# Sink attention on one core: the F32 product of exponentials and values, made as three products of rounded parts

## The chip, the cores and the metric

The kernel runs on one core of a Trainium2 chip. The metric is the device time of one execution in microseconds (us). A core has TensorE (PE in the profile; its weight loads are PEld), VectorE (DVE), ScalarE (ACT), GpSimd (POOL) and SyncE (SP, which here only issues DMAs). Each engine works through its own list of instructions in order and waits on semaphores that the others raise.

## The reference: one sink attention among many stages

The whole program is one block of two mixers (sink attention beside differential attention, then gated linear attention), a second block with three branches, and a mixture of experts, all in F32. The change concerns the sink attention alone: 8 query heads in 2 groups that share keys and values, head width 64, 1024 tokens in a grid and 256 tokens of context. A block of 128 queries sees its own block of keys, the neighbouring one on each side and the whole context; a learned sink column takes part in the softmax and has no value.

```python
def sink_attention(qg, k, v, sink, valid):
    s = jnp.einsum('bqhgd,bkhd->bhgqk', qg, k).astype(jnp.float32) * ATTN_SCALE
    if valid is not None:
        s = jnp.where(valid, s, NEG_INF)
    sink_col = jnp.broadcast_to(sink.astype(jnp.float32).reshape(1, A_KV_HEADS, A_GROUP, 1, 1),
                                s.shape[:-1] + (1,))
    p = jax.nn.softmax(jnp.concatenate([s, sink_col], axis=-1), axis=-1)[..., :-1]
    return jnp.einsum('bhgqk,bkhd->bqhgd', p, v.astype(jnp.float32))
...
        kb = lax.dynamic_slice_in_dim(kp, start, band, axis=1)
        vb = lax.dynamic_slice_in_dim(vp, start, band, axis=1)
...
        return sink_attention(qb, jnp.concatenate([kb, kc], axis=1),
                              jnp.concatenate([vb, vc], axis=1), sink, valid)
```

## The kernel before

`wide_attention_phase` is called twice: with `sink` true for this stage, and for the forgetting attention of the second block (`fox` in the code). What follows is the sink stage.

The work is cut into 20 units, u0 to u19: ten query blocks of 128 tokens for each of the two groups, the four heads of the group side by side in 512 columns. A unit has as many key blocks as its queries see: 4 in u0 and u10, 5 in u1 to u6 and u11 to u16, 4 in u7 and u17, 2 (the context alone) in u8, u9, u18 and u19; 84 in all.

A unit is worked on in two ways. Two units ahead, TensorE makes its scores once with queries as rows (`pre`, L2084, in "pieces": a piece of the band and one of the context for each head, or the context alone in u8, u9, u18, u19), and DVE takes the maximum of each row (`reduce`, L1950). The pieces pass through three PSUM buffers, so that a fourth piece waits for the maximum of the first. `combine` (L1958 to L1970) turns the maxima into rows that are added to the scores, and ACT takes the exponential of the sink on the way (`sinks`, L1914). Then, in the unit itself, for each key block:

- TensorE makes the scores again with keys as rows, in two matmuls and a third for a mask (`scores_t`, L2108 to L2116), into one of two PSUM buffers;
- ACT takes the exponential (`exps`, L1894) into one of three buffers `probs_t`;
- TensorE multiplies by the values (`pv`, L2130) and adds up in PSUM. The values stand beside 64 columns of ones, so that the sum of the exponentials comes out in the lower half of the product. This product is in F32; the profile shows an F32 product as two matmuls. The scores are in F32R, a rounded F32, which is one matmul.

`add_sinks` (L2122) opens each unit's sum with the sink. When a unit is done, ACT takes the logarithm of the sum and the exponential of its negative (`root`, L1902 and L1904), DVE multiplies the output by that and by a gate (`output`, L1986 and L1989), and GpSimd issues two stores (L1882). The order on each engine is written out by hand: TensorE issues the scores of block b + 1 ahead of the product of block b; ACT does `root` of the unit before right behind the first exponential of a unit, and the copy of transposed rows (`copy_rows`, L1918) behind the second; DVE does two maxima, then `output` of the unit before, then the rest of the maxima.

```python
                for b in range(B):
                    exps(n, b)
                    if b == 0 and n >= 1:
                        root(n - 1)
                    if b == min(1, B - 1) and n + 1 < NU:
                        copy_rows(n + 1)
```

Of the kernel before, what the change touches and what calls it, by code (L numbers as in the profile page):

```python
# [1701 lines left out]
def wide_attention_phase(nc, E, NT, units, keys, values, sink, consts, into=None, ahead=(), early={}):  # L1702
# [6 lines left out]
    with ExitStack() as ctx:  # L1709
# [6 lines left out]
        NPC = max(pc for u in units for _, pc, _, _, _ in u.pieces) + 1  # L1716
        qs, q2 = (sb(n, [P, QS, 512], F32R) for n in ("q_stack", "q_rows"))
        kh, kl = (sb(n, [P, CS, NTP], F32R) for n in ("k_hi", "k_lo"))
        v1 = sb("v_ones", [P, VS, 2, NB, P])
        pT, rl = sb("probs_t", [P, 3, 512]), sb("recip", [P, 2, 512])  # L1720
        if sink:
            vraw, out = sb("v_raw", [P, NT]), sb("o_t", [64, 3, 512])
        else:
            vhead, vtail = E.X[:, 0:4, C0:C0 + 256], sb("v_raw_tail", [P, NT - T])
            fout = [E.X[:, 4 + 2 * i:6 + 2 * i, C0:C0 + 256] for i in range(2)]
            o_hi, ahead_in = sem("o_hi_ready"), sem("next_loaded")
        mx, nm, rows = sb("max", [P, 2, 4, NPC]), sb("neg_max", [P, 2, 4]), sb("rows", [P, 2, 4, 4])
        if sink:
            gate, sel_raw, sel = sb("gate", [64, 3, 512]), sb("select_raw", [P, P]), sb("select", [P, P], F32R)
            nsc, es = sb("neg_sink_raw", [P, 8]), sb("sink_exp", [P, 2, 4])  # L1730
        SP = [ps(f"scores{i}", [P, 512]) for i in range(3)]
        ST = [ps(f"scores_t{i}", [P, 512]) for i in range(2)]
        O = [ps(f"outputs{i}", [P, 512]) for i in range(2)]
# [68 lines left out]
        def _(eng):  # L1802
# [11 lines left out]
            def load_values(p):  # L1814
                if p >= 1:
                    eng.wait_ge(t_done, t_no["v", p - 1, NG - 1] + 1)
                if sink:
                    eng.dma_start(vraw[:], values[p]).then_inc(v_in, 16)
# [51 lines left out]
        @block.gpsimd  # L1870
        def _(eng):
            eng.memset(q2[64:128, :, :].bitcast(F32), 0.0).then_inc(q_set, 1)
            eng.wait_ge(q_set, 1)
            eng.memset(v1[:, :, 0, :, HD:], 1.0).then_inc(ones_set, 1)
            eng.wait_ge(ones_set, 1)
            eng.memset(v1[:, :, 1, :, 0:HD] if fox else v1[:, :, 1, :, HD:], 1.0).then_inc(ones_set, 1)
            if fox:
                return
            for n, u in enumerate(units):
                eng.wait_ge(out_ready, n + 1)  # L1880
                for i in range(NP):
                    eng.dma_start(u.out[i], part(out[:, n % 3, :], i)).then_inc(stored[n % 3], 16)  # L1882
            for s in range(3):
                eng.wait_ge(stored[s], 16 * NP * ((NU - s + 2) // 3))

        @block.scalar
        def _(eng):
            def exps(n, b):
                q = blocks_before[n] + b
                tok, w, c0, _, _ = units[n].blocks[b]  # L1890
                eng.wait_ge(st_done, q + 1)
                if q >= 3:
                    eng.wait_ge(pv_done, q - 2)
                eng.activation(pT[0:w, q % 3, c0:512], ST[q % 2][0:w, c0:512], ACT.Exp, scale=SCALE).then_inc(exped, 1)  # L1894

            def root(n):
                eng.wait_ge(pv_done, blocks_before[n + 1])
# [26 lines left out]
            for n, u in enumerate(units):  # L1924
                B = len(u.blocks)
                for b in range(B):
                    exps(n, b)
                    if b == 0 and n >= 1:
                        root(n - 1)
                    if b == min(1, B - 1) and n + 1 < NU:  # L1930
                        copy_rows(n + 1)
                    if fox and b == 2 and n >= 1:
                        output_high(n - 1)
                if sink and n + 2 < NU:
                    sinks(n + 2)
# [5 lines left out]
        def _(eng):  # L1941
# [56 lines left out]
            def values_in(p, g):  # L1998
# [6 lines left out]
                ins = None  # L2005
                for a in range(2):
                    vc = slice(HD * a, HD * a + HD) if fox else slice(0, HD)
                    if full:
# [47 lines left out]
        def _(eng):  # L2056
# [67 lines left out]
            def pv(n, b):  # L2124
                u, q = units[n], blocks_before[n] + b
                tok, w, c0, _, _ = u.blocks[b]
                eng.wait_ge(exped, q + 1)
                if fox and b == 0 and n >= 2:
                    eng.wait_ge(o_read, n - 1)
# [10 lines left out]
            rows_t(0)  # L2140
            if sink:
                eng.wait_ge(sel_ready, 1)
            eng.wait_ge(ones_set, 2)
            for n, u in enumerate(units):
                B = len(u.blocks)
                if n == first_of_pair[u.pair]:
# [4 lines left out]
                for b in range(B):  # L2151
# [6 lines left out]
                            rows_t(n + 1)  # L2158
                    for i in pieces_at(n, b):
                        pre(n + 2, i)  # L2160
                    pv(n, b)

# [1232 lines left out]
```

## Time and profile before

| | |
|---|---|
| median of 3 runs | 3179.25 us (3178.79 to 3180.73) |
| the profiled execution | 3180.37 us, span 3178.6 us |
| TensorE busy over the span | 88% |
| DVE, ACT, GpSimd busy over the span | 52%, 41%, 6% |
| mean granted TensorE clock | 0.94 |

The span is the time from the first to the last instruction in the trace; the execution's own time is 1.8 us longer. Shares over the whole span mix stages that are limited by different engines; the sink stage is some 6% of the span. Times in timelines count from the start of the span. A matmul's shown duration reaches past the start of the next one, since matmuls are pipelined: how long one holds the engine is read from start to start.

### The profile page before, as it was taken

What the parts mean: (1) busy time and instruction counts of PE and PEld (TensorE: products, weight loads), DVE (VectorE), ACT (ScalarE), POOL (GpSimd) and SP (SyncE); (2) the same over time, 40 slices, a digit from 0 to 9 for tenths busy, and PEclk for the clock granted to TensorE, in tenths of its full rate; (3) what the DMA queues carried; (4) which work ended last, traced back from release to release, by engine and by line L of the source; (5) the groups of instructions that cost most, each with busy time, mean ns of one, the idle gap of its engine ahead of it and who ended that gap; (6) DMA issues with size and microseconds to landing.
All of it is one profiled execution on the core that took longest, in us unless ns stands there. A gap on an engine that the chain in (4) does not pass through costs nothing. (4 is left out here: it accounts for less than half of the span.)

```text
span 3178.6 us, 35759 instructions
## 1 busy us (share of the span) xinstructions
PE 2794.2 (88%) x13540; PEld 2179.4 (69%) x13540; DVE 1658.0 (52%) x2708; ACT 1295.5 (41%) x2204; POOL 192.2 (6%) x268
## 2 busy tenths in 40 slices
PE   7999998978887999995986999999989899588883
PEld 3767885547776778882654799987856588366772
DVE  5566545647774340004773356641134483578886
ACT  4444212546774231113433231111324411478886
POOL 0000000110000000000000000000000030012110
PEclk8999998989998999996988999999999999799996
DMA  5233444642303032212114123332363151589985
GB/s 231 98 133 120 166 149 125 166 132 59 92 9 121 28 134 90 88 67 87 49 68 168 53 82 103 127 100 80 106 177 76 57 175 47 182 300 354 325 295 208
DMA packets 143870, 415.32 MB, mean 131 GB/s; under 512 B 23586, under 2 KB 47906, under 8 KB 142420
## 3 DMA queue, kind: packets, MB, share of 16 engines
q1 hardware_dynamic: 101748, 272.91, 26.0%
q0 software_dynamic: 24208, 69.70, 6.6%
q10 hardware_dynamic: 17744, 70.43, 6.1%
q8 instruction: 108, 1.77, 0.2%
q14 instruction: 62, 0.51, 0.1%
HBM read 322.21 MB, written 106.47 MB: 135 GB/s over the span
## 5 line engine op out<-in xcount | busy, mean ns | idle before, releaser
L1100 PE MATMUL acc<-act_hi,w_hi 128*128 128x512 f32 (+3 forms) x2512 | 721.8, 376 | 58.9 <-DVE act_lo L857 38.4
L1100 PE MATMUL acc<-act_lo,w_hi 128*128 128x512 f32 (+3 forms) x2512 | 701.7, 368 | 0.0
L1100 PE MATMUL acc<-act_hi,w_lo 128*128 128x512 f32 (+3 forms) x2512 | 700.1, 368 | 0.0
L1100 PEld LDWEIGHTS acc<-act_hi,w_hi 128*128 128x128 f32 x2512 | 449.5, 189 | 162.9 <-DVE w_lo L762 54.4
L762 DVE TENSOR_TENSOR w_lo<-w_stage,w_hi 128x1024 fp32r<-128x1024 f32 x126 | 154.2, 1225 | 736.2 <-ACT w_hi L583 736.1
L1100 PEld LDWEIGHTS acc<-act_lo,w_hi 128*128 128x128 f32 x2512 | 447.4, 190 | 75.8
L1100 PEld LDWEIGHTS acc<-act_hi,w_lo 128*128 128x128 f32 x2512 | 446.4, 189 | 76.6
L583 ACT ACTIVATE w_hi<-w_stage 128x1024 fp32r<-128x1024 f32 x126 | 133.1, 1057 | 845.3 <-PE acc L1100 818.9
L2849 DVE SCALAR_TENSOR_TENSOR expert_lo<-expert_stage,params,expert_hi 128x512 fp32r<-128x512 f32 x248 | 172.2, 747 | 58.3 <-ACT expert_hi L2765 57.8
L1950 DVE TENSOR_REDUCE max<-scores 128x1 f32<-128x256 f32 (+6 forms) x256 | 116.8, 482 | 146.1 <-PE scores L2089 84.7
L2765 ACT ACTIVATE expert_hi<-expert_stage,params 128x512 fp32r<-128x512 f32 x248 | 162.7, 714 | 63.0 <-PE expert_out L3070 32.3
L2130 PE MATMUL outputs<-probs_t,v_ones 128*128 128x512 f32 (+2 forms) x392 | 174.2, 526 | 2.0 <-ACT probs_t L1894 1.9
L1894 ACT ACTIVATE probs_t<-scores_t 128x512 f32<-128x512 f32 (+4 forms) x196 | 100.3, 513 | 114.8 <-PE scores_t L2116 112.9
L2108 PE MATMUL scores_t<-q_stack,k_hi 128*128 128x512 f32 (+4 forms) x196 | 123.6, 631 | 2.1 <-ACT q_rows L1918 2.1
L1481 DVE TENSOR_REDUCE stats<-scores 128x1 f32<-128x1280 f32 (+1 forms) x72 | 100.7, 1398 | 43.0 <-PE scores L1593 43.0
L3059 PE MATMUL expert_up<-expert_hi,slots_hi 128*128 128x512 f32 x248 | 102.3, 413 | 7.1 <-DVE slots_lo L2857 7.1
L694 ACT ACTIVATE out_stage<-acc 128x512 f32<-128x512 f32 (+1 forms) x162 | 78.1, 545 | 64.7 <-PE acc L1100 64.7
L1408 ACT ACTIVATE probs<-scores,stats 128x1280 f32<-128x1280 f32 (+1 forms) x80 | 92.2, 1153 | 24.8 <-DVE stats L1482 23.7
L2084 PE MATMUL scores<-k_hi,q_stack 128*128 128x256 f32 (+6 forms) x256 | 94.8, 394 | 6.1 <-DVE max L1950 2.8
L3061 PE MATMUL expert_up<-expert_hi,slots_lo 128*128 128x512 f32 x248 | 99.0, 399 | 0.0
L3060 PE MATMUL expert_up<-expert_lo,slots_hi 128*128 128x512 f32 x248 | 98.9, 399 | 0.0
L1588 PE MATMUL scores<-k_hi,q_stack 128*128 128x512 f32 (+1 forms) x208 | 81.0, 392 | 11.2 <-PEq L1709 9.4
(409 smaller groups left out, 4136.8 us busy)
## 6 DMA issues: line engine op xcount, KB each, us to landing
expert_stage<-in_exp_w SPq DMA_DIRECT2D x186, 512.0 KB, 5.7
w_stage<-in_w_in SPq DMA_DIRECT2D x43, 512.0 KB, 4.2
rope<-out_stage ACTq DMA_DIRECT2D x26, 640.0 KB, 3.6
proj<-out_stage ACTq DMA_DIRECT2D x26, 640.0 KB, 5.2
w_stage<-in_ab_w_in SPq DMA_DIRECT2D x26, 512.0 KB, 4.8
w_stage<-in_gla_w_in SPq DMA_DIRECT2D x25, 512.0 KB, 4.9
residual<-in_adaln_w POOLq DMA_DIRECT2D x24, 512.0 KB, 4.1
gates<-out_stage ACTq DMA_DIRECT2D x24, 512.0 KB, 3.3
```

What stands on the lines that cost most here:

```text
L583: eng.activation(whi[:, w % 2, :], stage[:, w % NSTG, :], ACT.Copy).then_inc(w_hi, 1)
L762: eng.tensor_tensor(wlo[:, w % 2, :], stage[:, w % NSTG, :], whi[:, w % 2, :].bitcast(F32), ALU.subtract).then_inc(w_lo, 1)
L1100: mmi = eng.matmul(a[:, t, 0:n], lhs[:, j.w % 2, kb:kb + P], rhs[:, c0 + k, off:off + n], start=first, stop=last)
L1481: chain(eng.tensor_reduce(st[:, q % 4, 0, 0:u.rows], s, AX, ALU.max))
L1894: eng.activation(pT[0:w, q % 3, c0:512], ST[q % 2][0:w, c0:512], ACT.Exp, scale=SCALE).then_inc(exped, 1)
L1950: eng.tensor_reduce(mx[:, n % 2, h, pc:pc + 1], SP[p % 3][:, 0:k1 - k0], AX, ALU.max).then_inc(max_done, 1)
L2108: eng.matmul(s[:, c0:512], kh[:, c, tok:tok + P], qs[:, n % QS, c0:512], start=True, stop=False)
L2130: eng.matmul(O[n % 2][:, c0:512], v1[0:w, u.pair % VS, u.side, tok // P, :], pT[0:w, q % 3, c0:512], start=fox and b == 0, stop=b == len(u ...
L2765: ins = eng.activation(whi[:, n % R, c], stage[:, n % NS, c], ACT.Copy, scale=gain_of(2 * i + q))
L2849: ins = eng.scalar_tensor_tensor(wlo[:, n % R, c], stage[:, n % NS, c], gain_of(2 * i + q), whi[:, n % R, c].bitcast(F32), ALU.mult, ALU.s ...
L3059: eng.matmul(UP[j % 2][:], uh, wh, start=k == 0, stop=False)
L3061: mm = eng.matmul(UP[j % 2][:], ul, wh, start=False, stop=k == KD - 1)
```

## The change

The F32 product becomes three F32R products: rounded exponentials by rounded values, rounded exponentials by the values' remainder, and the exponentials' remainder by rounded values. ACT makes the rounded exponentials by a copy (`probs_hi`), GpSimd subtracts them from the exponentials to get the remainder (`probs_lo`), and DVE makes the values' remainder once, at the start. A buffer of exponentials is free for the next when the remainder is made, no longer when the product is. TensorE issues the product of a block one step later, so that the last product of a unit comes inside the next unit. ACT does `root` of the unit before behind the second block and the copy of rows. GpSimd issues the stores of a unit behind the remainders of the next one. Several tiles move into the residual tile E.X, which this stage doesn't use otherwise; the profile will name them residual.

```diff
+            pT, out, gate = (flat[0:r, a:a + 1536].rearrange("p (b n) -> p b n", n=512) for r, a in ((P, 0), (64, 1536), (64, 3072)))
...
+            p_hi, p_lo = (sb(n, [P, 4, 512], F32R) for n in ("probs_hi", "probs_lo"))
+            v_lo = sb("v_lo", [P, 2, NB, P], F32R)
...
+            def probs_low(q):
+                eng.wait_ge(hi_ready, q + 1)
+                if q >= 4:
+                    eng.wait_ge(pv_done, q - 3)
+                eng.tensor_tensor(p_lo[:, q % 4, :], pT[:, q % 3, :], p_hi[:, q % 4, :].bitcast(F32), ALU.subtract).then_inc(lo_ready, 1)
+
+            def store(n):
                 eng.wait_ge(out_ready, n + 1)
                 for i in range(NP):
-                    eng.dma_start(u.out[i], part(out[:, n % 3, :], i)).then_inc(stored[n % 3], 16)
+                    eng.dma_start(units[n].out[i], part(out[:, n % 3, :], i)).then_inc(stored[n % 3], 16)
+
+            for n in range(NU):
+                for q in range(blocks_before[n], blocks_before[n + 1]):
+                    probs_low(q)
+                if n >= 1:
+                    store(n - 1)
+            store(NU - 1)
...
                 if q >= 3:
-                    eng.wait_ge(pv_done, q - 2)
+                    if sink:
+                        eng.wait_ge(lo_ready, q - 2)
+                    else:
+                        eng.wait_ge(pv_done, q - 2)
                 eng.activation(pT[0:w, q % 3, c0:512], ST[q % 2][0:w, c0:512], ACT.Exp, scale=SCALE).then_inc(exped, 1)
+                if sink:
+                    if q >= 4:
+                        eng.wait_ge(pv_done, q - 3)
+                    eng.wait_ge(exped, q + 1)
+                    eng.activation(p_hi[:, q % 4, :], pT[:, q % 3, :], ACT.Copy).then_inc(hi_ready, 1)
...
-                    if b == 0 and n >= 1:
+                    if fox and b == 0 and n >= 1:
                         root(n - 1)
                     if b == min(1, B - 1) and n + 1 < NU:
                         copy_rows(n + 1)
+                    if sink and b == 1 and n >= 1:
+                        root(n - 1)
...
+                    if full and sink:
+                        hi, x = v1[:, p % VS, a, 4 * g:4 * g + full, vc], TR[:, 0:full * P].rearrange("p (b a f) -> p a b f", a=2, f=HD)[:, a]
+                        eng.tensor_copy(hi, x).then_inc(v_hi_ready, 1)
+                        eng.wait_ge(v_hi_ready, 2 * g + a + 1)
+                        ins = eng.tensor_tensor(v_lo[:, a, 4 * g:4 * g + full, vc], x, hi.bitcast(F32), ALU.subtract)
...
+                if sink:
+                    vh, vl = v1[:, 0, u.side, tok // P, :], v_lo[:, u.side, tok // P, :]
+                    eng.wait_ge(hi_ready, q + 1)
+                    eng.matmul(O[n % 2][:], vh, p_hi[:, q % 4, :], start=False, stop=False, skip_group_check=True)
+                    eng.matmul(O[n % 2][:], vl, p_hi[:, q % 4, :], start=False, stop=False, skip_group_check=True)
+                    eng.wait_ge(lo_ready, q + 1)
+                    eng.matmul(O[n % 2][:], vh, p_lo[:, q % 4, :], start=False, stop=b == len(u.blocks) - 1,
+                               skip_group_check=True).then_inc(pv_done, 1)
+                    return
...
-                    pv(n, b)
+                    if fox:
+                        pv(n, b)
+                    else:
+                        if late is not None:
+                            pv(*late)
+                        late = n, b
+            if sink:
+                pv(*late)
```

What this does to the order is shown at two places. Line numbers of the changed kernel differ from those of the kernel before. ACT, the whole of u1 before: first exponential, root of u0 (L1902, L1904), second exponential, copy of rows, three exponentials, sink exponential of u3.

```order
L1894 ACTIVATE probs_t_91<-scores_t0_106 128x512
L1902 ACTIVATE recip_92<-outputs0_108 64x512
L1904 ACTIVATE recip_92<-recip_92 64x512
L1894 ACTIVATE probs_t_91<-scores_t1_107 128x512
L1918 ACTIVATE q_rows_87<-transposed_110 4x512
L1894 ACTIVATE probs_t_91<-scores_t0_106 128x512
L1894 ACTIVATE probs_t_91<-scores_t1_107 128x512
L1894 ACTIVATE probs_t_91<-scores_t0_106 128x512
L1914 ACTIVATE sink_exp_102<-sink_exp_102 128x4
```

ACT, the first nine of the fourteen instructions of u1 now: L1918 is the exponential, L1923 the new copy, L1947 the copy of rows, L1931 and L1933 the root.

```order
L1918 ACTIVATE residual<-scores_t0_107 128x512
L1923 ACTIVATE probs_hi_98<-residual 128x512
L1918 ACTIVATE residual<-scores_t1_108 128x512
L1923 ACTIVATE probs_hi_98<-residual 128x512
L1947 ACTIVATE q_rows_87<-transposed_111 4x512
L1931 ACTIVATE residual<-outputs0_109 64x512
L1933 ACTIVATE residual<-residual 64x512
L1918 ACTIVATE residual<-scores_t0_107 128x512
L1923 ACTIVATE probs_hi_98<-residual 128x512
```

The root has moved from the second place to the sixth, and each exponential has a copy behind it.

TensorE, from the last product of u0 (outputs0) to the first of u1 (outputs1) before:

```order
L2130 MATMUL outputs0_108<-probs_t_91,v_ones_90 128x512
L2108 MATMUL scores_t0_106<-q_stack_86,k_hi_88 128x512
L2111 MATMUL scores_t0_106<-mask 128x512
L2116 MATMUL scores_t0_106<-q_rows_87,k_lo_89 128x512
L2122 MATMUL outputs1_109<-q_rows_87,select_100 128x512
L2108 MATMUL scores_t1_107<-q_stack_86,k_hi_88 128x512
L2116 MATMUL scores_t1_107<-q_rows_87,k_lo_89 128x512
L2096 MATMUL transposed_110<-consts,rows_97 4x128 x4
L2084 MATMUL scores0_103<-k_hi_88,q_stack_86 128x384
L2086 MATMUL scores0_103<-mask 128x128 x2
L2130 MATMUL outputs1_109<-probs_t_91,v_ones_90 128x512
```

The same place now, from the third matmul of the last but one product of u0 (L2169, which reads GpSimd's remainder) to the first matmul of its last one (L2166):

```order
L2169 MATMUL outputs0_109<-probs_lo_99,v_ones_90 128x512
L2144 MATMUL scores_t0_107<-q_stack_86,k_hi_88 128x512
L2147 MATMUL scores_t0_107<-mask 128x512
L2152 MATMUL scores_t0_107<-q_rows_87,k_lo_89 128x512
L2158 MATMUL outputs1_110<-q_rows_87,select_95 128x512
L2144 MATMUL scores_t1_108<-q_stack_86,k_hi_88 128x512
L2152 MATMUL scores_t1_108<-q_rows_87,k_lo_89 128x512
L2132 MATMUL transposed_111<-consts,rows_93 4x128 x4
L2120 MATMUL scores0_104<-k_hi_88,q_stack_86 128x384
L2122 MATMUL scores0_104<-mask 128x128 x2
L2166 MATMUL outputs0_109<-probs_hi_98,v_ones_90 128x512
```

The last product of a unit has moved behind the first two score blocks of the next unit, and the last but one stands right in front of them.

## Rows read from the trace of the kernel before

**Rows 1.** Stretches: us, busy PE PEld DVE ACT POOL (x), PEclk, DMA share, GB/s

```profile
540.00:560.00 20.00, 20.00 (x92) 11.64 (x90) 12.40 (x38) 10.01 (x18) 2.39 (x4) 1.00 0.55 136
```

**Rows 2.** Groups of 520 to 690 us, ACT: busy us, mean ns, idle before

```profile
L1894 ACT ACTIVATE probs_t<-scores_t 128x512 f32<-128x512 f32 x84 | 50.2, 598 | 33.0 <-PE scores_t L2116 31.6
...
L1904 ACT ACTIVATE recip<-recip 64x512 f32<-64x512 f32 x20 | 12.6, 630 | 0.6
L1902 ACT ACTIVATE recip<-outputs 64x512 f32<-64x512 f32 x20 | 11.9, 594 | 1.7 <-PE outputs L2130 1.2
L1918 ACT ACTIVATE q_rows<-transposed 4x512 fp32r<-4x512 f32 x20 | 11.7, 586 | 0.7 <-PE transposed L2096 0.3
```

**Rows 3.** Timeline of TensorE: sink products that open u4 to u11, one neighbour

```profile
560.94 0.39 PE L2122 MATMUL outputs<-q_rows,select 128*128 128x512 f32 x1
561.17 0.40 PE L2108 MATMUL scores_t<-q_stack,k_hi 128*128 128x512 f32 x1
...
570.59 0.39 PE L2122 MATMUL outputs<-q_rows,select 128*128 128x512 f32 x1
...
579.79 0.39 PE L2122 MATMUL outputs<-q_rows,select 128*128 128x512 f32 x1
...
588.06 0.39 PE L2122 MATMUL outputs<-q_rows,select 128*128 128x512 f32 x1
...
594.66 0.40 PE L2122 MATMUL outputs<-q_rows,select 128*128 128x512 f32 x1
...
600.91 0.40 PE L2122 MATMUL outputs<-q_rows,select 128*128 128x512 f32 x1
...
607.66 0.40 PE L2122 MATMUL outputs<-q_rows,select 128*128 128x512 f32 x1
...
615.98 0.39 PE L2122 MATMUL outputs<-q_rows,select 128*128 128x512 f32 x1
```

**Rows 4.** Timeline of 565 to 571 us

```profile
565.90 1.02 PE L2130 MATMUL outputs<-probs_t,v_ones 128*128 128x512 f32 x2
...
566.99 0.40 PE L2116 MATMUL scores_t<-q_rows,k_lo 128*128 128x512 f32 x1
...
569.98 0.16 DVE L1958 TENSOR_REDUCE neg_max<-max 128x4 f32<-128x8 f32 x1
...
570.17 0.58 PE L2116 MATMUL scores_t<-q_rows,k_lo 128*128 128x512 f32 x1
...
570.78 0.60 ACT L1894 ACTIVATE probs_t<-scores_t 128x512 f32<-128x512 f32 x1
```

**Rows 5.** Groups of the whole span, ACT

```profile
L640 ACT ACTIVATE act_hi<-operand 128x512 fp32r<-128x512 f32 x32 | 19.3, 626 | 15.7 <-DMA operand<-mixed 15.5
```

**Rows 6.** Line L1341, in the next stage: ns min/median/max, forms

```profile
L1341 POOL TENSOR_TENSOR o_t<-o_t,gate x36: 446/454/726, 733.8 to 973.6; 128x128 f32<-128x128 f32 x32, 128x256 f32<-128x256 f32 x4
```

**Rows 7.** Timeline of 776 to 778 us, in the next stage

```profile
776.26 1.55 DVE L1498 SCALAR_TENSOR_TENSOR diff_w<-probs,unit_stats 128x1280 f32<-128x1280 f32 x1
...
777.05 0.36 ACT L1443 ACTIVATE o_t<-transposed,subln 128x128 f32<-128x128 f32 x1
...
777.49 0.63 POOL L1341 TENSOR_TENSOR o_t<-o_t,gate 128x128 f32<-128x128 f32 x1 [6.76 <-ACT o_t L1443]
```

**Rows 8.** Timeline of 594 to 597 us, in u8

```profile
594.86 0.60 ACT L1894 ACTIVATE probs_t<-scores_t 128x512 f32<-128x512 f32 x1
...
596.92 0.67 DVE L1986 TENSOR_TENSOR o_t<-outputs,recip 64x512 f32<-64x512 f32 x1
```

**Rows 9.** Timeline of 509 to 510 us, the start of the stage

```profile
509.77 0.55 PE L2084 MATMUL scores<-k_hi,q_stack 128*128 128x256 f32 x1 [2.06 <-DMA k_lo<-rope]
```

**Rows 10.** Timeline of 678 to 688 us, u18 and u19

```profile
678.85 0.60 ACT L1894 ACTIVATE probs_t<-scores_t 128x512 f32<-128x512 f32 x1
...
687.36 0.63 ACT L1904 ACTIVATE recip<-recip 64x512 f32<-64x512 f32 x1
```

**Rows 11.** A stretch of the next stage, columns as in rows 1

```profile
840.00:850.00 10.00, 6.57 (x43) 5.55 (x42) 9.11 (x17) 5.75 (x13) 0.63 (x1) 1.00 0.73 177
```

More of the change, by code:

```diff
@@ L1718, in wide_attention_phase @@
         kh, kl = (sb(n, [P, CS, NTP], F32R) for n in ("k_hi", "k_lo"))
-        v1 = sb("v_ones", [P, VS, 2, NB, P])
-        pT, rl = sb("probs_t", [P, 3, 512]), sb("recip", [P, 2, 512])
+        v1 = sb("v_ones", [P, VS, 2, NB, P], F32R if sink else F32)
         if sink:
-            vraw, out = sb("v_raw", [P, NT]), sb("o_t", [64, 3, 512])
+            flat = E.X[:].rearrange("p k n -> p (k n)")
+            pT, out, gate = (flat[0:r, a:a + 1536].rearrange("p (b n) -> p b n", n=512) for r, a in ((P, 0), (64, 1536), (64, 3072)))
+            rl, vraw = flat[:, 4608:5632].rearrange("p (b n) -> p b n", n=512), flat[:, 5632:5632 + NT]
         else:
+            pT, rl = sb("probs_t", [P, 3, 512]), sb("recip", [P, 2, 512])
             vhead, vtail = E.X[:, 0:4, C0:C0 + 256], sb("v_raw_tail", [P, NT - T])
@@ L1728, in wide_attention_phase @@
         if sink:
-            gate, sel_raw, sel = sb("gate", [64, 3, 512]), sb("select_raw", [P, P]), sb("select", [P, P], F32R)
+            sel_raw, sel = sb("select_raw", [P, P]), sb("select", [P, P], F32R)
             nsc, es = sb("neg_sink_raw", [P, 8]), sb("sink_exp", [P, 2, 4])
+            p_hi, p_lo = (sb(n, [P, 4, 512], F32R) for n in ("probs_hi", "probs_lo"))
+            v_lo = sb("v_lo", [P, 2, NB, P], F32R)
+            hi_ready, lo_ready, v_hi_ready = sem("probs_hi_ready"), sem("probs_lo_ready"), sem("v_hi_ready")
         SP = [ps(f"scores{i}", [P, 512]) for i in range(3)]
@@ L1817, in load_values @@
                 if sink:
-                    eng.dma_start(vraw[:], values[p]).then_inc(v_in, 16)
+                    eng.dma_start(vraw, values[p]).then_inc(v_in, 16)
                 else:
@@ L1873, in _ @@
             eng.wait_ge(q_set, 1)
-            eng.memset(v1[:, :, 0, :, HD:], 1.0).then_inc(ones_set, 1)
+            eng.memset(v1[:, :, 0, :, HD:].bitcast(F32), 1.0).then_inc(ones_set, 1)
             eng.wait_ge(ones_set, 1)
-            eng.memset(v1[:, :, 1, :, 0:HD] if fox else v1[:, :, 1, :, HD:], 1.0).then_inc(ones_set, 1)
+            eng.memset((v1[:, :, 1, :, 0:HD] if fox else v1[:, :, 1, :, HD:]).bitcast(F32), 1.0).then_inc(ones_set, 1)
             if fox:
                 return
-            for n, u in enumerate(units):
+            eng.wait_ge(ones_set, 2)
+            eng.memset(v_lo[:, :, :, HD:].bitcast(F32), 0.0).then_inc(ones_set, 1)
+            def probs_low(q):
[4 more added lines that the diff above has]
+            def store(n):
                 eng.wait_ge(out_ready, n + 1)
                 for i in range(NP):
-                    eng.dma_start(u.out[i], part(out[:, n % 3, :], i)).then_inc(stored[n % 3], 16)
+                    eng.dma_start(units[n].out[i], part(out[:, n % 3, :], i)).then_inc(stored[n % 3], 16)
[5 more added lines that the diff above has]
+            store(NU - 1)
             for s in range(3):
@@ L2007, in values_in @@
                     vc = slice(HD * a, HD * a + HD) if fox else slice(0, HD)
-                    if full:
+                    if full and sink:
[3 more added lines that the diff above has]
+                        ins = eng.tensor_tensor(v_lo[:, a, 4 * g:4 * g + full, vc], x, hi.bitcast(F32), ALU.subtract)
+                    elif full:
                         ins = eng.tensor_copy(v1[:, p % VS, a, 4 * g:4 * g + full, vc],
@@ L2142, in _ @@
                 eng.wait_ge(sel_ready, 1)
-            eng.wait_ge(ones_set, 2)
+            eng.wait_ge(ones_set, 3 if sink else 2)
+            late = None
             for n, u in enumerate(units):
```

## The prediction

> **What bounds the kernel now.** I read the trace by stage. First the table of stretches: in the middle of the sink stage TensorE is busy in every microsecond at a granted clock of 1.00, the full 2.4 GHz, while ACT is busy half the time and GpSimd 12% [rows 1]. Then the groups of this stage: 84 exponentials, one per key block, of 0.598 us each; per unit one logarithm (0.594), one reciprocal exponential (0.630) and one copy of transposed rows (0.586) on ACT [rows 2]. Then the timeline of TensorE for the starts of the units, which are what the change has to shorten: from one sink product to the next. A unit of five blocks takes 9.65 us (u4, 560.94 to 570.59; u1 to u4 and u11 to u14 are alike), u5 9.20, u6 8.27, u7 6.60, u8 6.25, u9 6.75, u10 8.32 [rows 3]. u5 and u6 are shorter because they prepare units with fewer score pieces or masks: TensorE's own work sets the period. u15 to u17 repeat u5 to u7.
>
> **What is taken from TensorE.** An F32 product starts at 565.90 and two matmuls later a rounded one starts at 566.99 [rows 4]. Rounded products of 512 columns with different weights follow each other at 0.23 us (560.94 to 561.17) [rows 3], so the F32 product holds the engine 1.09 - 0.23 = 0.86 us. Three rounded ones take 0.69. TensorE gains 0.17 us a block, 0.85 in a unit of five, 84 x 0.17 = 14.3 us in all, provided nothing else becomes the limit.
>
> **What is added to ACT and GpSimd.** Each block gets a copy of 128x512 from SBUF to a rounded tile on ACT; the same shape takes 0.626 us in another stage [rows 5]. A block then costs ACT 0.60 + 0.04 (wait for its own result) + 0.63 + 0.02 = 1.29 us, and a five-block unit 6.45 + 0.59 + 0.59 + 0.63 = 8.26, and with some 0.3 for the small sink exponential and gaps 8.56. That is just under TensorE's new 8.80, so ACT is no longer free to be early. On GpSimd each block gets a two-operand subtraction of 128x512. No such size is in the trace; 128x128 has a median of 0.454 and 128x256, the longest, takes 0.726 [rows 6]. A straight line gives 0.726 + 2 x 0.272 = 1.27 us. Bounds: 0.73 (the larger row, if more columns cost nothing) and about 2.0 (if rounding the result is extra work for it); I take 1.27, the line through the only rows. From ACT to GpSimd a result takes 0.08 us (777.05 + 0.36 to 777.49) [rows 7]; I use 0.08 for the way on to TensorE too.
>
> **A five-block unit, walked** from its first exponential. ACT's order is now E0, C0, E1, C1, row copy, logarithm, reciprocal, E2, C2, E3, C3, E4, C4, sink. E0 and E1 with copies end at 2.56, the three per-unit operations at 4.46, E2 at 5.08, C2 at 5.75, C3 at 7.04. GpSimd subtracts block 2 from 5.83 to 7.10 and block 3 from 7.12 to 8.39. TensorE issues the product of block 3 after the last score pieces, and *in front of* the next unit's first scores. Its third matmul waits for the remainder of block 3 until 8.47 and holds 0.23. Behind it stand the next unit's scores, masked: 0.42 to the last matmul, which takes 0.40, and 0.03 to ACT (the scores of 570.17 end with 0.58 at 570.75, the exponential starts 570.78) [rows 4]. The next E0 starts at 8.47 + 0.23 + 0.85 = 9.55. So the period is 9.55, not 8.80: TensorE's gain turns into a wait for GpSimd. Against 9.65 that is -0.10 for each of eight units (-0.8); but also 9.55 against 9.20 in u5 and u15 (+0.7) and against 8.27 in u6 and u16 (+2.6), because the chain doesn't get shorter where there is less to do on TensorE. In the four-block u7 and u17 the product that is waited for is that of block 2: 7.10 + 0.08 + 0.23 + 0.67 = 8.08 against 6.60 (+3.0).
>
> **The moved root.** The logarithm and reciprocal of the unit before stand right behind E0 now; they move behind C0, E1, C1 and the row copy and end 4.46 us into the unit. Behind them on DVE stand the output multiplications (0.67 + 0.68), and behind those the maxima of score pieces 2 onward; TensorE can hold only three unreduced pieces. In u8 the output multiplication starts 2.06 us after the first exponential now (594.86 to 596.92) [rows 8]; it will start at 4.48 and end at 5.85. u8 has only two blocks, and all its last four pieces stand in front of its first product: piece 5 goes at 6.3, piece 7 at 7.0, the product at 7.3 and the next scores at 8.0, so u8 takes about 8.65 (+2.4), and u9, by the same walk with wider pieces, 8.98 (+2.2). u10 (four blocks, eight pieces): 9.4 (+1.1). In the five-block units the delay lies under the wait for GpSimd.
>
> **Start and end.** At the start six subtractions on DVE make the values' low parts; TensorE waits 2.06 us there for a key load [rows 9], which hides most of it; without that cover it would be some 2.5, I take +0.5. The end is a bare chain: from the first exponential of u18 to the end of the last reciprocal it is 687.36 + 0.63 - 678.85 = 9.14 us [rows 10]. New: u18 4.46 (ACT alone); then u19's first subtraction stands behind the stores of u17, which wait for u17's output (5.88 into u18) and end 2.9 us into u19; two subtractions to 5.46, product, logarithm and reciprocal end at 7.23. 11.69 in all, +2.55.
>
> Sum so far: -0.8 + 0.7 + 2.6 + 3.0 + 2.4 + 2.2 + 1.1 + 0.5 + 2.55 = +14.2 us. u0 has no unit before it, so no late root; I take nothing for it.
>
> **GpSimd and DVE at once.** The multiplication at 777.49 took 0.63 instead of 0.454: DVE's operation with two SBUF operands ran until 776.26 + 1.55 = 777.81 [rows 7], so GpSimd lost 0.18 of the 0.32 us that overlapped. In the changed units GpSimd subtracts from 7.12 to 9.68 without a gap, and there DVE combines the maxima (from about 8.6), with two such operations ahead of the sink exponential, on which ACT waits before the next E0. Without a collision that chain takes 0.80 us (569.98 to 570.78) [rows 4] and ends at 9.40, just hidden. If DVE had to wait until 9.68 with the first of them, E0 would come at 10.28, +0.73. Bounds 0 and 0.73 in 13 units (0 to 9.5 us). No row shows DVE waiting; by the share of the GpSimd row, 0.18/0.32 of the 0.87 us that overlap, it is 0.49, 6.3 us in all. The sum is +20.5.
>
> The Trainium skill, page "SBUF — State Buffer", section "Who interferes with whom", says that a DVE instruction with two SBUF inputs and a GpSimd instruction that reads SBUF share a read interface, and that the one that comes second is blocked until the first has finished. By that it would be the full 0.73, and the sum +23.7. The row at 777.49 agrees for GpSimd's side only.
>
> The profiled run took 3180.37, so +20.5 gives 3200.9; the median of the runs lies 1.1 below that run: 3200. The clock adds nothing: even with TensorE busy 66% of a stretch it stayed at 1.00 [rows 11]. The stages behind are not touched.
>
> **Rivals.** (a) *DVE never waits for GpSimd*: the chain alone, +14.2, 3193. For it: no row shows such a wait. (b) *DVE is blocked for the whole of it*: +23.7, 3203. (c) *No change*: GpSimd's subtraction costs little for more columns and the chain falls away; then ACT's own 8.56 to TensorE's 8.80 sets the five-block units (-0.85 x 8 - 0.4 x 2 + 0.3 x 2 = -7.0), u7 and u17 take ACT's 7.3 (+1.4), and u8 to u10, start and end keep about 7: near +1.5, 3181. It decides if the subtraction is under about 0.5 us; against it the slope of rows 6. (d) *Faster*: TensorE stays the bound everywhere, with the late root hidden too, and gives back its 14.3 us: 3166. It needs the first scores of a unit to find the remainder of block 3 ready before TensorE gets there, at 7.9 us; the serial ACT order alone ends C3 at 7.04, so the subtraction would have to take 0.8 us at most and the root's lateness in u8 to u10 nothing. (e) *GpSimd itself is the bound*: at 2.0 us a subtraction, a five-block unit takes 5 x 2.0 + 1.2 (two stores) = 11.2, about 1.9 more in each of twelve than in the walk, with the short units some +35, 3215.
>
> **Numbers.** A change of 0.2%, 6.4 us, is about what a measurement of this kernel can tell from none. Forecast (partial collisions, 3197 to 3202) 0.28; (a) 0.24; (b) 0.18; (c) 0.12; (d) 0.08; (e) 0.10. Slower 0.80, same 0.12, faster 0.08. The range takes in (a), the forecast, (b) and the nearer parts of (c) and (e): 3186 to 3212.
>
> **What would show it.** Right: TensorE's starts of five-block units 9.5 to 10.3 us apart, with waits on GpSimd's remainder in the group of third products; u8 and u9 near 8.7 and 9.0; subtractions near 1.27 us; ACT idle before the first exponential of each unit. Wrong: units at 8.8 us with TensorE without waits; subtractions under 0.8 or near 2 us; output multiplications no later in the unit than now; or a granted clock under 1.00 inside the stage, which would make each product dearer.

## The result, and the profile after

The changed kernel takes 3200.39 us (median of 4 runs, 3194.38 to 3207.68), the kernel before beside it 3179.60 (4 runs): a ratio of 1.0065 with a 95% interval of 1.0045 to 1.0084, so slower by 20.8 us. Predicted were 3200 and a range of 3186 to 3212. The median is the middle of a gap: two runs took 3194.38 and 3195.48, two 3205.31 and 3207.68.

The profiled run of the changed kernel took 3194.38, only 14.0 more than that of before. The sink stage alone explains more than this. It opens with a function load on ACT and ends where the next stage has its own. By the timelines of ACT, the stage takes 197.76 us before (the first two lines) and 216.40 after (the last two), which is 18.64 more:

```profile
498.33 1.28 ACT L205 ACT_TABLE_LOAD   x1 [3.46 <-DMA proj<-out_stage]
...
696.09 1.28 ACT L205 ACT_TABLE_LOAD   x1 [8.09 <-PEq L1709]
...
498.19 1.28 ACT L205 ACT_TABLE_LOAD   x1 [3.46 <-DMA proj<-out_stage]
...
714.59 1.28 ACT L205 ACT_TABLE_LOAD   x1 [8.10 <-PEq L1709]
```

The next stage takes 1.6 us more; the others together 6.3 less. Those others differ as much between executions of kernels that share them: the last long one, 362.1 before and 358.7 here, lies between 356.3 and 366.0 in the runs below. I therefore compare kernels by their sink stage and its units, and use the medians for the total.

By the starts of the sink products, as in [rows 3], the 18.64 us divide like this:

| units | before | after | difference | predicted |
|---|---|---|---|---|
| stage start to u0 | 22.86 | 22.76 | -0.1 | +0.5 |
| u0 | 10.80 | 6.97 | -3.8 | 0 |
| u1 to u4, u11 to u14 | 77.19 | 79.45 | +2.3 | +3.1 |
| u5, u15 | 18.40 | 19.91 | +1.5 | +1.7 |
| u6, u16 | 16.55 | 19.93 | +3.4 | +3.6 |
| u7, u17 | 13.20 | 17.49 | +4.3 | +3.5 |
| u8, u9, u10 | 21.32 | 29.73 | +8.4 | +5.7 |
| u18 to the stage's end | 17.44 | 20.16 | +2.7 | +2.55 |

The predicted column gives each of the twelve five-block units and u7 its 0.49 us of GpSimd and DVE at once.

The table of stretches (busy times of PE, PEld, DVE, ACT, POOL, then the granted clock) answers to [rows 1]. In the middle TensorE is no longer busy throughout and GpSimd went from 2.39 to 15.01 of 20 us. Around u8 to u10 the clock falls too (second line before, third after). The last stretch reaches past the stage's last matmuls, where the clock falls in the kernel before as well (0.50 from 692 to 696 us there):

```profile
540.00:560.00 20.00, 19.08 (x98) 12.63 (x97) 12.58 (x37) 15.54 (x29) 15.01 (x15) 1.00 0.52 133
...
600.00:620.00 20.00, 19.20 (x94) 11.34 (x92) 14.02 (x48) 11.30 (x21) 2.39 (x4) 1.00 0.78 189
...
600.00:620.00 20.00, 13.85 (x58) 9.47 (x58) 11.04 (x36) 8.87 (x17) 7.55 (x9) 0.83 0.67 158
700.00:720.00 20.00, 8.10 (x24) 5.59 (x24) 6.11 (x9) 6.62 (x9) 6.16 (x8) 0.67 0.29 87
```

The groups of this stage (busy us, mean ns, idle before it and its releaser) show the new work at its forecast price, 1283 ns for a subtraction and 633 for a copy. They also show two tiny steps of DVE, L1991 and L1992, at 521 and 278 ns; before, both took 162 (the last lines, L1960 and L1961). Behind them ACT's sink exponential waits 35.4 us. That wait isn't new, it was 42.6 us before; what is new is what its end hangs on:

```profile
L1891 POOL TENSOR_TENSOR probs_lo<-residual,probs_hi 128x512 fp32r<-128x512 f32 x82 | 103.4, 1283 | 66.6 <-ACT probs_hi L1923 66.6
L1923 ACT ACTIVATE probs_hi<-residual 128x512 fp32r<-128x512 f32 x83 | 52.5, 633 | 7.4
L1991 DVE SCALAR_TENSOR_TENSOR neg_max<-neg_max,neg_sink_raw 128x4 f32<-128x4 f32 x18 | 9.4, 521 | 0.6
L1992 DVE SCALAR_TENSOR_TENSOR sink_exp<-neg_max,params 128x4 f32<-128x4 f32 x18 | 5.0, 278 | 0.6
L1943 ACT ACTIVATE sink_exp<-sink_exp 128x4 f32<-128x4 f32 x18 | 3.7, 206 | 35.4 <-DVE sink_exp L1992 35.4
...
L1960 DVE SCALAR_TENSOR_TENSOR neg_max<-neg_max,neg_sink_raw 128x4 f32<-128x4 f32 x18 | 2.9, 162 | 0.6
L1961 DVE SCALAR_TENSOR_TENSOR sink_exp<-neg_max,params 128x4 f32<-128x4 f32 x18 | 2.9, 162 | 0.6
L1914 ACT ACTIVATE sink_exp<-sink_exp 128x4 f32<-128x4 f32 x18 | 3.7, 205 | 42.6 <-DVE sink_exp L1961 42.6
```

The timeline at the end of u4 (start, duration) shows how that comes about. GpSimd's last three subtractions run from 564.16 to 567.93. DVE starts L1991 at 567.45 and ends it at 567.94, with GpSimd. Then come the 0.16 us step, the sink exponential on ACT, and E0 of u5 at 568.29. TensorE's first scores of that unit had ended at 567.36 + 0.59 = 567.95:

```profile
564.16 3.77 POOL L1891 TENSOR_TENSOR probs_lo<-residual,probs_hi 128x512 fp32r<-128x512 f32 x3 [1.91 <-ACT probs_hi L1923]
567.26 0.16 DVE L1989 TENSOR_REDUCE neg_max<-max 128x4 f32<-128x8 f32 x1
567.45 0.49 DVE L1991 SCALAR_TENSOR_TENSOR neg_max<-neg_max,neg_sink_raw 128x4 f32<-128x4 f32 x1
567.98 0.16 DVE L1992 SCALAR_TENSOR_TENSOR sink_exp<-neg_max,params 128x4 f32<-128x4 f32 x1
567.36 0.59 PE L2152 MATMUL scores_t<-q_rows,k_lo 128*128 128x512 f32 x1
568.18 0.21 ACT L1943 ACTIVATE sink_exp<-sink_exp 128x4 f32<-128x4 f32 x1 [1.67 <-DVE sink_exp L1992]
568.29 0.58 ACT L1918 ACTIVATE residual<-scores_t 128x512 f32<-128x512 f32 x1
```

It is so in the whole stage. Of these two steps, 17 start while a subtraction runs: each takes 0.39 to 1.21 us and ends within 0.02 us of it. The other 23 take 0.16 us. The maxima take 0.40 to 0.56 us with a subtraction running or without.

In u8 the output multiplication starts at 601.16, 4.44 us after the first exponential at 596.72 (forecast 4.48; 2.06 in [rows 8]), and TensorE stands still for 2.96 us until a maximum behind that multiplication makes room for a score piece:

```profile
601.16 0.68 DVE L2017 TENSOR_TENSOR residual<-outputs,residual 64x512 f32<-64x512 f32 x1 [2.16 <-ACT residual L1933]
602.96 0.71 PE L2120 MATMUL scores<-k_hi,q_stack 128*128 128x256 f32 x2 [2.96 <-DVE max L1981]
605.86 0.63 PE L2144 MATMUL scores_t<-q_stack,k_hi 128*128 128x512 f32 x1
```

After this stop a matmul of 512 columns takes 0.63 instead of 0.39. In u9 the stop comes again, and there the logarithm (L1931) first waits 1.15 us for u8's last product, so that the output multiplication starts 5.64 us into the unit:

```profile
610.02 0.59 ACT L1931 ACTIVATE residual<-outputs 64x512 f32<-64x512 f32 x1 [1.15 <-PE outputs L2169]
```

### The profile page after: what moved, and what is told of

It reads as the page before. It is cut to its first block and busy times, and to the rows that moved or that the text cites. A ratio compares the mean times of both kernels' runs of the same rounds, so it can differ in the third digit from the quotient of the medians.

```text
span 3192.6 us, 36264 instructions
## 1 busy us (share of the span) xinstructions
PE 2789.6 (87%) x13624; PEld 2191.6 (69%) x13624; DVE 1669.1 (52%) x2714; ACT 1341.2 (42%) x2288; POOL 298.5 (9%) x353
## 5 line engine op out<-in xcount | busy, mean ns | idle before, releaser
L1891 POOL TENSOR_TENSOR probs_lo<-residual,probs_hi 128x512 fp32r<-128x512 f32 x84 | 106.0, 1284 | 66.6 <-ACT probs_hi L1923 66.6
L2144 PE MATMUL scores_t<-q_stack,k_hi 128*128 128x512 f32 (+4 forms) x196 | 99.2, 506 | 3.0 <-ACT q_rows L1947 2.1
L1645 PE MATMUL outputs<-v,probs_t 128*128 128x128 f32 x672 | 86.2, 275 | 0.7 <-ACT probs_t L1395 0.7
```

The costliest lines, as they stand in the source:

```text
L1891: eng.tensor_tensor(p_lo[:, q % 4, :], pT[:, q % 3, :], p_hi[:, q % 4, :].bitcast(F32), ALU.subtract).then_inc(lo_ready, 1)
L2144: eng.matmul(s[:, c0:512], kh[:, c, tok:tok + P], qs[:, n % QS, c0:512], start=True, stop=False)
```

## The experiments

Two theories stood against each other for the five-block unit. By the first, the third product stands in front of the next unit's first scores, and TensorE waits there for the remainder (the prediction's walk). By the second, DVE's small steps stand in front of E0 and wait for GpSimd. For u8 to u10 the theory was the late root.

**Root back behind the first block** (ACT):

```
-                    if fox and b == 0 and n >= 1:
+                    if b == 0 and n >= 1:
                         root(n - 1)
...
-                    if sink and b == 1 and n >= 1:
-                        root(n - 1)
```

> The changed kernel with one thing undone: the logarithm and reciprocal of the unit before stand behind the first block's exponential and copy again, not behind the second's. Late-root theory: u8, u9 and u10, which took 9.26, 10.55 and 9.92 us with the granted clock down to 0.57 there, return to about 6.5, 7.0 and 8.5 with the clock at 1.00, 7.7 us in all, and the five-block units keep their 9.95, so about 3192. Rival, that u8 to u10 are long because products wait for rounding and subtraction: nothing returns, 3200.

Measured: 3220.22, ratio 1.0118 (1.0100 to 1.0137), stage 236.65; u2 to u4 11.02, u8 10.04. My expectation was wrong in every number. The last product of a unit now comes so late that ACT, with the logarithm at this place, waits for it in front of E1, in every unit (22.8 us in all; here 0.95):

```profile
564.77 0.59 ACT L1931 ACTIVATE residual<-outputs 64x512 f32<-64x512 f32 x1 [0.95 <-PE outputs L2167]
```

So the late root can't be undone alone: it belongs to the late product.

**First scores ahead of the last product but one** (TensorE):

```
                 scores_t(n, 0)
+                while len(late) > 1:
+                    pv(*late.pop(0))
...
-                        if late is not None:
-                            pv(*late)
-                        late = n, b
+                        late.append((n, b))
+                        while len(late) > (2 if b == B - 1 else 1):
+                            pv(*late.pop(0))
```

> The changed kernel with one product moved on TensorE: the product of a unit's last block but one is issued behind the next unit's first scores, not in front of them. Theory that TensorE waits for the remainder in front of the scores: a five-block unit falls from 9.96 to between 8.8 (TensorE's own work) and 9.0, u5 and u15 to 8.7, u6 and u16 to 8.6 (ACT's own work), u7 and u17 to 7.4, u8 to u10 stay; 8 x 1.05 + 2 x 1.25 + 2 x 1.35 + 2 x 1.3 = 16 us, about 3184. Rival, that GpSimd and VectorE at once (maxima and sink exponential late) set the unit: the period stays above 9.6, 3196 to 3200.

Measured: 3202.81, ratio 1.0073 (1.0057 to 1.0089), stage 219.13; u2 to u4 9.97. Nothing is gained there, and little elsewhere (u6 and u16 9.71 and 9.72): the first theory is refuted. In the timeline the scores are there at 567.93 + 0.58 = 568.51, 1.13 us before E0, and E0 still comes right behind the sink exponential:

```profile
567.93 0.58 PE L2152 MATMUL scores_t<-q_rows,k_lo 128*128 128x512 f32 x1
568.80 0.49 DVE L1991 SCALAR_TENSOR_TENSOR neg_max<-neg_max,neg_sink_raw 128x4 f32<-128x4 f32 x1
569.53 0.20 ACT L1943 ACTIVATE sink_exp<-sink_exp 128x4 f32<-128x4 f32 x1 [1.68 <-DVE sink_exp L1992]
569.64 0.58 ACT L1918 ACTIVATE residual<-scores_t 128x512 f32<-128x512 f32 x1
```

**Both edits.**

> The changed kernel with both edits: root behind the first block again, and the next unit's first scores ahead of the last product but one. If the two costs are separate, they add up: 16 and 7.7 us off 3200, about 3177, just below the kernel before (3179.6). If they are one chain, it comes out near the better of the two alone, 3184.

Measured: 3220.15, ratio 1.0122 (1.0101 to 1.0143); u2 to u4 11.04. Neither case of the expectation came (3177 or 3184): it repeats the run with the root back.

**The kernel before with the late root alone**:

```
-                    if b == 0 and n >= 1:
+                    if fox and b == 0 and n >= 1:
                         root(n - 1)
...
                         copy_rows(n + 1)
+                    if sink and b == 1 and n >= 1:
+                        root(n - 1)
```

> The kernel before (F32 product) with one thing of the change alone: the logarithm and reciprocal stand behind the second block's exponential and the row copy. Without the rounding copies they start 1.2 us later, not 2.4. Late-root theory: u8 and u9 about 1.1 us longer each, u10 0.5, the end 0.6, everything else hidden, about 3183. If the clock falls in u8 to u10 too, 2 to 3 us more, 3186. If TensorE has slack there, 3180, no change.

Measured: 3183.29, ratio 1.0010 (0.9999 to 1.0021), so not told apart from before by time. Its trace does tell: u8 8.10 against 6.25, u9 8.42 against 6.75, u10 8.68 against 8.32, u1 to u4 9.65, stage 199.77 against 197.76. The late root hurts exactly in the short units, +3.9 us there though it starts only 1.2 us later, and not in the five-block ones.

**One operand in the small steps** (DVE):

```
-   chain(eng.scalar_tensor_tensor(m, m, -1.0, nsc[:, u.sinks:u.sinks + 4], ALU.mult, ALU.min))
+   chain(eng.tensor_scalar(m, m, -1.0, None, ALU.mult))
...
+   eng.tensor_scalar(es[:, s, :], m, SCALE, None, ALU.mult).then_inc(es_in, 1)
```

> The changed kernel, with the two small VectorE steps ahead of the sink exponential reading one SBUF operand instead of two: the minimum with the sink's own score and the sink's bias are left out of them. Theory that VectorE is blocked by GpSimd there: the first of them falls from 0.49 to 0.16 us, the sink exponential comes 0.3 us earlier, and E0 is then held by TensorE's first scores, which stand behind the third product: period 9.62 to 9.66 instead of 9.96, 13 units, 3196. Rival, that the step is slow for another reason (a late input): it stays at 0.49 and the period at 9.96.

Measured: 3203.07, ratio 1.0062 (1.0042 to 1.0083); units 9.97. The step keeps its 0.50 us and again ends with GpSimd, now at 566.23 + 3.75 = 569.98, while the reduction just ahead, one operand too, takes 0.16 with GpSimd running:

```profile
566.23 3.75 POOL L1891 TENSOR_TENSOR probs_lo<-residual,probs_hi 128x512 fp32r<-128x512 f32 x3 [1.92 <-ACT probs_hi L1923]
569.31 0.16 DVE L1989 TENSOR_REDUCE neg_max<-max 128x4 f32<-128x8 f32 x1
569.51 0.50 DVE L1991 TENSOR_SCALAR neg_max<-neg_max 128x4 f32<-128x4 f32 x1
```

So the number of operands isn't what matters here, and the edit didn't separate the theories as I had meant it to. The run without a remainder, below, does: with no subtraction on GpSimd the same step takes 0.16. The Trainium skill, page "SBUF — State Buffer", section "Who interferes with whom", also says that a copy, a cast or a tensor_scalar can run in a mode that takes the pair of SBUF ports shared by DVE and GpSimd, and that a tensor_reduce never contends on trn2. The trace agrees with both, 0.50 and 0.16.

**Sink exponential behind the next unit's first block**, rows transposed and copied a block later:

```
+                    if sink and b == 0 and 1 <= n < NU - 1:
+                        sinks(n + 1)
-                    if b == min(1, B - 1) and n + 1 < NU:
+                    if b == min(2 if sink else 1, B - 1) and n + 1 < NU:
                         copy_rows(n + 1)
...
```

> The changed kernel with the sink exponential of two units ahead behind the next unit's first block on ScalarE, and the transposition of rows and its copy one block later; nothing is left out. Then nothing of VectorE's chain stands in front of E0. Theory that the third product in front of the first scores would hold E0 next: period 9.62 in u1 to u5 and u11 to u15. Rival, that only VectorE's chain held it: the period falls to 8.8 to 9.0.

Measured: 3221.80, ratio 1.0122 (1.0103 to 1.0141), stage 239.43; u1 to u4 10.67, u8 14.66 and u9 14.94. Neither case. E0 waits for nothing of DVE's now, but DVE's last two small steps meet the subtractions of blocks 0 and 1, each stands still for one of them, and TensorE waits 1.64 us for the rows:

```profile
563.33 1.26 DVE L2000 CAST rows<-sink_exp 128x4 fp32r<-128x4 f32 x1 [1.09 <-ACT sink_exp L1943]
564.62 1.25 DVE L2001 TENSOR_TENSOR rows<-sink_exp,rows 128x4 fp32r<-128x4 f32 x1
565.92 0.60 PE L2132 MATMUL transposed<-consts,rows 128*4 128x128 f32 x4 [1.64 <-DVE rows L2001]
```

**Outputs behind the maxima in the short units** (DVE):

```
-                for i in range(min(2, M)):
+                K = min(M, 2 if fox or B > 4 else 8 if B == 2 else 4)
+                for i in range(K):
                     reduce(n + 2, i)
                 if n >= 1:
                     output(n - 1)
...
```

> The changed kernel with the output multiplications on VectorE behind all eight maxima of the two-block units, and behind four in the four-block units, not behind two. Late-root theory: TensorE no longer waits for room for score pieces in u8 to u10; u8 and u9 fall from 9.26 and 10.55 to about 7.0 and 7.5, u10 to 9.0, the granted clock stays at 1.00 there; 6 to 7 us off, about 3193. Rival, that u8 to u10 are set by the chain of ScalarE, GpSimd and VectorE: they stay within 0.5 us.

Measured: 3193.55, ratio 1.0046 (1.0030 to 1.0062), stage 210.32. u8 takes 5.94, u9 7.20 and u10 9.61 (expected 9.0), the five-block units 9.95 to 9.99. The late-root theory holds, with its size: 7.0 us less in u8 to u10, and the clock stays up (in the changed kernel this stretch had 13.85 and 0.83):

```profile
600.00:620.00 20.00, 17.00 (x88) 10.85 (x86) 15.61 (x50) 12.87 (x24) 11.60 (x13) 1.00 0.73 172
```

**Three edits together.**

> The changed kernel with three edits together: sink exponential later, the next unit's first scores ahead of the last product but one, output multiplications behind the maxima in the short units. If each takes away one of three waits in a row, the period is TensorE's own or ScalarE's, 8.8 to 9.0 in u1 to u6 and u11 to u16, u7 7.5, u8 to u10 as in the run with the outputs behind: 16 + 6 us off, about 3178, level with the kernel before. If ScalarE's order of 8.6 and GpSimd together hold more, 3186.

Measured: 3210.60, ratio 1.0086 (1.0066 to 1.0106). u1 took 8.86, u2 11.06, u3 and u4 10.06, u8 11.60, u12 12.50. TensorE now waits for DVE's rows, 20.9 us in all. In u2 a small step, started while GpSimd was still issuing its stores, stands still for 3.43 us, to the end of both subtractions behind them:

```profile
538.74 1.27 POOL L1896 DMA_DIRECT2D mixed<-residual  x2
539.14 3.43 DVE L1997 TENSOR_TENSOR rows<-neg_max,rows 128x4 fp32r<-128x4 f32 x1
540.01 2.53 POOL L1891 TENSOR_TENSOR probs_lo<-residual,probs_hi 128x512 fp32r<-128x512 f32 x2
542.91 0.60 PE L2134 MATMUL transposed<-consts,rows 128*4 128x128 f32 x4 [2.07 <-DVE rows L2001]
```

So the price of a blocked step has no bound of one subtraction. Why this one waits for both isn't shown.

**No remainder** (TensorE; GpSimd only issues the stores, and a buffer of exponentials is free when its rounded copy is made):

```
-                    eng.wait_ge(lo_ready, q + 1)
-                    eng.matmul(O[n % 2][:], vh, p_lo[:, q % 4, :], start=False,
+                    eng.matmul(O[n % 2][:], vh, p_hi[:, q % 4, :], start=False,
...
```

> The changed kernel without GpSimd's subtraction: the third product reads the rounded exponentials a second time, so the remainder is left out of the result; products, copies and the late root are as in the change. Theory that GpSimd (its 1.28 us in the chain, and VectorE standing still while it runs) is what lengthens the units: u1 to u6 and u11 to u16 fall from 9.96 to TensorE's 8.8 to 8.9, u7 to 7.3, u8 to u10 keep the late root, about 3200 - 14 - 4 = 3182. Rival, that the copies on ScalarE and the order of the work are enough: 9.5 or more.

Measured: 3186.13, ratio 1.0021 (1.0008 to 1.0033), stage 205.49; u1 to u4 9.39 to 9.42, u9 10.50. GpSimd is worth 0.55 us of a five-block unit, not the 1.1 that I gave it. What remains above 8.8 are two waits for DVE: L1987 takes 0.16 here, yet the sink exponential waits 1.13 for that chain, and TensorE 0.25 for room behind the late outputs:

```profile
563.55 0.39 PE L2116 MATMUL scores<-k_hi,q_stack 128*128 128x256 f32 x1 [0.25 <-DVE max L1977]
566.10 0.16 DVE L1987 SCALAR_TENSOR_TENSOR neg_max<-neg_max,neg_sink_raw 128x4 f32<-128x4 f32 x1
566.49 0.20 ACT L1939 ACTIVATE sink_exp<-sink_exp 128x4 f32<-128x4 f32 x1 [1.13 <-DVE sink_exp L1988]
```

**Remainder on VectorE** (`probs_low` moved from GpSimd to DVE):

```
+                    for b in range(B):
+                        for i in pieces_at(n, b):
+                            reduce(n + 2, i)
+                        if b == B - 1 and n + 2 < NU:
+                            combine(n + 2)
+                        probs_low(blocks_before[n] + b)
+                        if b == 1 and n >= 1:
+                            output(n - 1)
...
```

> The changed kernel with the remainder made on VectorE, between the maxima, in place of GpSimd; nothing is left out. VectorE then has about 8 maxima of 0.43, two output steps of 0.68, five subtractions of 0.68 and 1.2 of small steps in a five-block unit, 9.4 us, and nothing blocks it. If a subtraction at half the time and no blocking decide: 9.4 to 9.6 in all five-block units, u8 and u9 near 7.5 because the outputs come behind all maxima but four, about 3189. Rival, that VectorE's order makes new waits: 10 or more, 3200 or above.

Measured: 3187.63, ratio 1.0024 (1.0013 to 1.0036), stage 207.98; u1 to u4 9.72, u6 9.13, u8 7.51, u9 9.20 (not 7.5). Nothing is blocked: the small steps all take 0.16 to 0.18. 8.4 us of the stage's 18.6 come back.

**Four edits.** To the three: DVE's last two steps (`sink_rows`) go into the next unit behind its first maxima, and the rows are transposed at the third block.

```
+                if sink and 1 <= n < NU - 1:
+                    sink_rows(n + 1)
...
+                    if b == ({5: 2}.get(B, 1) if sink else 0):
                         if n + 1 < NU:
                             rows_t(n + 1)
...
```

> The run with three edits, and a fourth: VectorE's last two small steps on the sink exponential come in the next unit behind its first maxima, and TensorE transposes the rows one block later again, so that nobody waits for VectorE while GpSimd blocks it; nothing is left out. If the blocking costs only where somebody waits for it: 8.8 to 9.0 in u1 to u6 and u11 to u16, about 3177. If VectorE standing still delays its maxima too: 9.6 or more, 3190.

Measured: 3205.23, ratio 1.0084 (1.0067 to 1.0101). The units alternate: 8.82, 10.08, 8.82, 10.07. The starts of u3, u4 and u5:

```profile
547.21 0.39 PE L2172 MATMUL outputs<-q_rows,select 128*128 128x512 f32 x1
...
556.03 0.39 PE L2172 MATMUL outputs<-q_rows,select 128*128 128x512 f32 x1
...
566.10 0.39 PE L2172 MATMUL outputs<-q_rows,select 128*128 128x512 f32 x1
```

In u3 (8.82) no wait of TensorE is on its rows and DVE's cast takes 0.52. In u4 (10.07) the cast and the gate multiplication, 0.68 otherwise, meet GpSimd, and TensorE waits behind them:

```profile
559.12 1.25 DVE L2008 CAST rows<-sink_exp 128x4 fp32r<-128x4 f32 x1
561.20 1.59 DVE L2027 TENSOR_TENSOR residual<-residual 64x512 f32<-64x512 f32 x1
563.31 0.39 PE L2134 MATMUL scores<-k_hi,q_stack 128*128 128x256 f32 x1 [0.50 <-DVE max L1981]
```

In this order u6 and u16 take 14.4 and u8 11.1 (in u6 a small step stands still for 3.61, and TensorE waits 3.24 for the rows), which eats what the others save.

**Shared**: first two blocks on GpSimd, the others on VectorE (in u18 and u19 all on VectorE), outputs behind the maxima in u8 and u9, first scores ahead.

```
+                    e = 1 if (B > 2 and b >= 2) or (B == 2 and len(lo_of) > 70) else 0
...
```

> Put together from the runs so far, nothing left out: GpSimd makes the remainders of a unit's first two blocks, while VectorE has maxima, which it doesn't block; VectorE makes those of the blocks behind, so GpSimd rests when VectorE's small steps ahead of the sink exponential come. In u8 and u9 the outputs stand behind all eight maxima; the next unit's first scores go ahead of the last product but one. If blocking and the slow subtraction were what held the units: 9.1 in u1 to u4 and u11 to u14, u5 8.9, u6 8.7, u7 7.5, u8 6.0, u9 7.2, and the end 1 us longer than in the kernel before: level with the kernel before, 3181. If VectorE's own work holds them, 9.6 as in the run with all remainders on VectorE, 3187.

Measured: 3185.90, ratio 1.0020 (1.0009 to 1.0030), stage 203.30, the shortest with the three products. The small steps take 0.16 or 0.17 again. u8 and u9 are at 5.98 and 7.21, but u2 to u4 at 9.71, no better than with all remainders on VectorE: DVE's outputs, remainders, maxima and small steps follow each other from 563.02 to 568.14 there, and E0 comes right behind the sink exponential that waits for their end. No version beat the kernel before.

## Why the prediction was right, point by point

**TensorE's gain** was right: 0.17 us a block gives 8.80, and u1 and u3 of the four edits take 8.82. **The prices** of the subtraction (1.27 forecast, 1.283 measured) and of the copy (0.626, 0.633) were right.

**The five-block unit** has the right length by a partly wrong step. "The next E0 starts at 8.47 + 0.23 + 0.85 = 9.55" is nearly the time of the scores (ready at 9.65, 0.31 us before E0 comes), but not the end of the chain: moving the product away gained nothing. What ends last is ACT's C2, then three subtractions (3.77), then DVE's small step, which ends with them, then 0.36 to E0: 9.96.

**GpSimd and DVE at once**: 0.49 a unit by a share of the overlap was the wrong mechanism. DVE stands still until GpSimd is through, as rival (b) had it; in front of u17 one such step takes 1.15 us. But (b)'s price of 0.73 was too large: the blocked step ends with GpSimd, so only 0.36 us lies behind it, where I had counted 0.60, and GpSimd ends at 9.60 instead of 9.68. 9.96 lies between 9.55 and (b)'s 10.28, and so near my 10.04: luck, since the share of the overlap has no part in it. The run without the subtraction puts GpSimd's whole part at 0.55 us a unit; the rest above 8.80 lies, by the two waits left in that run, in DVE's chain and the late outputs, and no run parts these two.

**The moved root** was right in mechanism, shown from both sides (late root alone +3.9 in u8 to u10, outputs behind the maxima -7.0), and too small: +8.4 for +5.7. u8 was near its forecast (9.26 for 8.65). u9 (10.55 for 8.98) was not. "The clock adds nothing" failed here: the walk priced every matmul at the full clock, and after the stop in u8 the granted clock fell (0.83 over 600 to 620), which the prediction itself named as a sign of being wrong. The walk also had no wait of u9's logarithm for u8's last product (1.15 us). How much of u9's 1.6 us the clock has wasn't separated from this wait and the second stop.

**u0**: "I take nothing for it" was off by -3.8. Before, the granted clock is 0.50 from 520 to 524 us and 0.70 from 524 to 528; after, it is 1.00 in both, and I had priced neither. How much of this is the change's stays open; part of it is luck of the profiled run: of the twelve profiles with three products, three have 1.00 by 520 us (u0 6.97 or 6.98); in the nine others u0 takes 8.7 to 9.0.

**The end** was right: from u18's first exponential to the last reciprocal 11.83 for 11.69. **The start** was hidden, as the wait for the key load allowed.

That the sum of 20.5 us meets 20.8 so closely is luck. In the stage 18.64 us were measured, with errors of -3.8 in u0 and +2.7 in u8 to u10 that partly cancel, and 20.8 is a distance to a median that lies some 5 us from every run. Two rivals were also misadded: (e)'s 1.9 us a unit should be 11.2 - 9.55 = 1.65, and (d)'s 3166 leaves out the 1.1 us between profiled run and median. Neither enters the forecast.

## What to carry to other kernels

In this kernel a cheaper matmul form would have paid only if the work that feeds it had stayed off the chain that starts the next unit. Look for the last wait in front of the unit's first instruction, here a 128x4 step of DVE, before crediting TensorE's saving. Work given to an idle GpSimd wasn't free for DVE: count each small cast, tensor_scalar or two-operand step that can meet such a subtraction as waiting at least to its end. If a per-unit step is moved later, check the shortest units first, and what its new place is tied to: here neither root nor product could move back alone.

## What the runs showed of the hardware

Beside GpSimd's 128x512 subtractions a 128x4 step of 0.17 us took up to 3.61 us (four edits, u6), a 64x512 multiplication 1.59 instead of 0.68, while maxima and reductions kept their times. The delay goes the other way too: a subtraction that began 0.09 us behind DVE's gate multiplication took 1.72 instead of 1.28 (outputs behind the maxima, 593.71). The stop of TensorE of 3 us in u8 was followed by granted clocks of 0.57, 1.00, 0.84 and 0.73 in the four stretches of 4 us from 604 to 620, and by 512-column matmuls of 0.63 us instead of 0.39.
